# Nine slots for the expert weights, with the low parts written over them, and another order of the places, in a two-layer diffusion backbone with experts

### What is the reference?

```python
def moe_ffn(h, w_router, b_router, w_gate, w_up, w_down):
    ...
    aff = jax.nn.sigmoid((tok @ w_router).astype(jnp.float32))
    ...
    e_idx = g_sel[:, None] * EXPERTS_PER_GROUP + lax.top_k(in_group, TOP_K)[1]
    w_sel = jnp.take_along_axis(aff, e_idx, axis=1)
    w_sel = w_sel / jnp.sum(w_sel, axis=-1, keepdims=True)
    ...
    xs = tok_pad[row_tok].reshape(n_blk, EXPERT_BLOCK, D_MODEL)

    def expert_block(args):
        xb, e = args
        hb = jax.nn.silu(xb @ w_gate[e]) * (xb @ w_up[e])
        return hb @ w_down[e]

    ys = lax.map(expert_block, (xs, blk_expert)).reshape(n_rows, D_MODEL)
    out = jnp.zeros((n_tok + 1, D_MODEL), ys.dtype).at[row_tok].add(ys * row_w[:, None].astype(ys.dtype))
    return out[:n_tok].reshape(shape)

def reference(x, c, ctx, ...):
    ...
    for l in range(DEPTH):
        last = l == DEPTH - 1
        ...
        hl = modulate(rms_norm(xl, norm_mix[l]), sh1, sc1)
        ...
        pl = hl @ w_in[l]
        xl = xl + g1 * mix_tokens(pl, kc, vc, (rows, cols), *mixer_weights)
        if not last:
            xc = xc + cg1 * mix_tokens(pc, kc, vc, None, *mixer_weights)
        h2l = modulate(rms_norm(xl, norm_ffn[l]), sh2, sc2)
        xl = xl + g2 * moe_ffn(h2l, w_router, b_router, *experts)
        if not last:
            h2c = modulate(rms_norm(xc, norm_ffn[l]), csh2, csc2)
            xc = xc + cg2 * moe_ffn(h2c, w_router, b_router, *experts)
    return rms_norm(xl, norm_final)
```

### Which lines change?

The low part of a quarter is written over the quarter itself, so the ring's twelve halves become nine slots and three high parts. Raw slots 6 to 8 lie where the low parts were. A slot is free again once the products of its quarter are done, at full and 64-slot places alike, and the turns from 180 on use six slots, so that each layer ends as the mixers' loads need it. Each layer keeps its number of full and 64-slot places (10 and 6, 9 and 7), but their order changes. Semaphores of the branch for experts with over 128 rows are merged; that part is cut here.

```diff
@@ -29,7 +29,8 @@
 HALF = SLOT // 2
-N_RAW, N_SPLIT = 6, 3
+N_RAW, N_HIGH, N_SLOT = 6, 3, 9
+SLOT_TURNS = 180
 N_BANK = 7
 MOD_BANK = 7
 EARLY_BANK = 5
@@ -39,7 +40,7 @@
 FEW = 64
 TOKENS = 4 * P
 NOBODY = 1 << 20
-KINDS = ["WW" + "WNWNWN" * 2 + "WW", "WW" + "NW" * 6 + "NW"]
+KINDS = ["WW" + "NW" * 6 + "WW", "WWNN" + "WN" * 5 + "WW"]
 FIXED = {0: 0, 1: 1, NE - 1: 2}
 W_OFF = {"q": 0, "kv": 512, "f": 768, "v": 1280, "x1": 1792, "x2": 2304, "ga": 2816, "gf": 3840, "gh": 4864}
 ROWS_PER_PART = 64
@@ -134,6 +135,16 @@
 def splits_before(l, n):
     return sum(wide_quarter(i, k) for i in range(l + 1) for k in range(n if i == l else PER_LAYER))
+
+
+def slot_of(n):
+
+    return n % N_SLOT if n < SLOT_TURNS else n % N_RAW
+
+
+def users(i, n):
+
+    return [m for m in range(n) if slot_of(m) == i]
 def used_after(l, n):
@@ -426,7 +437,7 @@
             slot_at[key] = (s, 16 * loads[2 * s])
             n_mix += 1
         base_loads.append(list(loads))
-        loads = [x + PER_LAYER // N_RAW for x in loads]
+        loads = [x + len(users(i, PER_LAYER)) for i, x in enumerate(loads)]
@@ -551,8 +562,8 @@
         def parts(name, shape, at):
             return nc.alloc_sbuf_tensor_at(name, shape, F32R, offset=at)
-        w_hi = parts("w_hi", [P, N_SPLIT, HALF], ring_at + 4 * M)
-        w_lo = parts("w_lo", [P, N_SPLIT, HALF], ring_at + 4 * (M + N_SPLIT * HALF))
+        w_hi = parts("w_hi", [P, N_HIGH, HALF], ring_at + 4 * M)
+        w_lo = parts("w_lo", [P, N_HIGH + N_SLOT, HALF], ring_at)
         hexpT_hi = parts("hexpT_hi", [P, 2, KB, P], hT_at)
         hexpT_lo = parts("hexpT_lo", [P, 2, KB, P], hT_at + 4 * 2048)
         xsT_hi = parts("xsT_hi", [P, 2, KB, P], mixed_at + 4 * 2048)
@@ -780,8 +792,17 @@
                 return o_hi[:, (q + 2) % 4, :]
             return m_hi[:, q, :]
+        def place_of(i):
+
+            return i if i < N_RAW else i + N_HIGH
+
         def raw(i):
-            return ring[:, i * HALF:(i + 1) * HALF]
+            return ring[:, place_of(i) * HALF:(place_of(i) + 1) * HALF]
+
+        def loaded_at(l, n):
+
+            i = slot_of(n)
+            return slot_loaded[i], 16 * (base_loads[l][i] + len(users(i, n)) + 1)
         EXPERT_CHUNKS = (("w_exp_gate", 0), ("w_exp_up", 0), ("w_exp_gate", 1), ("w_exp_up", 1),
                          ("w_exp_down", 0), ("w_exp_down", 1))
@@ -926,23 +947,20 @@
                         stands[e] = sp.value_load(of_rank[0:1, r:r + 1], min_val=0, max_val=NE - 1)
                     return stands[e]
-                def free_after(n):
-
-                    if wide_quarter(l, n):
-                        return lo_done, splits_before(l, n) + 1
-                    return w_used, used_after(l, n)
-
                 def load(e, p):
                     n = stream(e, p)
-                    i = n % N_RAW
-                    if n < N_RAW:
-                        wait_place(i)
-                        if i // 2 == 2:
+                    i = slot_of(n)
+                    if n < N_SLOT:
+                        if i < N_RAW:
+                            wait_place(i)
+                        if i // 2 >= 2:
                             sp.wait_ge(mm_done, DONE[("o", l, 1, tokens_of(l)[-1])])
+                        if i >= N_RAW:
+                            sp.wait_ge(dve_took, TAKEN[("o", l, 1, tokens_of(l)[-1])])
                     else:
-                        sp.wait_ge(*free_after(n - N_RAW))
+                        sp.wait_ge(w_used, used_after(l, users(i, n)[-1]))
                     sp.dma_start(raw(i).rearrange("p (k n) -> p k n", k=2),
                                  quarter_w(l, EXPERT_W[p // 4], expert_in(e if p < 8 else e - 1), p % 4))\
                         .then_inc(slot_loaded[i], 16)
@@ -953,7 +971,7 @@
                 for p in range(8, PER_EXPERT):
                     load(NE, p)
                 for i in range(N_RAW):
-                    owner[i] = free_after(PER_LAYER - N_RAW + i)
+                    owner[i] = (w_used, used_after(l, users(i, PER_LAYER)[-1]))
                 o = over[l]
                 sp.wait_ge(routed, 4 * l + 4)
@@ -1595,22 +1612,20 @@
                         logits(l, T[k - 2])
                     if k:
                         transposed(l, T[k - 1])
-                loaded = base_loads[l]
                 def high(e, p):
                     n = stream(e, p)
                     if not wide_quarter(l, n):
                         return
-                    i = n % N_RAW
-                    act.wait_ge(slot_loaded[i], 16 * (loaded[i] + n // N_RAW + 1))
-                    if n < N_SPLIT:
+                    act.wait_ge(*loaded_at(l, n))
+                    if n < N_HIGH:
                         act.wait_ge(dve_took, TAKEN[("o", l, 1, T[-1])])
                     else:
-                        held = [m for m in range(n % N_SPLIT, n, N_SPLIT) if wide_quarter(l, m)]
+                        held = [m for m in range(n % N_HIGH, n, N_HIGH) if wide_quarter(l, m)]
                         act.wait_ge(w_used, used_after(l, held[-1]))
-                    nc.scalar.activation(w_hi[:, n % N_SPLIT, :], raw(i), ACT.Copy).then_inc(hi_done, 1)
+                    nc.scalar.activation(w_hi[:, n % N_HIGH, :], raw(slot_of(n)), ACT.Copy).then_inc(hi_done, 1)
                 nc.scalar.activation(c_raw[:, 1, l:l + 1], c_raw[:, 1, l:l + 1], ACT.Sigmoid)
                 high(0, 0)
@@ -1719,7 +1734,7 @@
                         t.then_inc(o["he"], 1)
                     act.wait_ge(o["d"], OVER_BLOCKS[l] * NE)
                 if l + 1 < DEPTH:
-                    act.wait_ge(lo_done, splits_before(l, PER_LAYER))
+                    act.wait_ge(w_used, (l + 1) * PER_LAYER)
                     for _ in split_high(("in", l + 1, "v")):
                         pass
                     for g in (2, 3):
@@ -2334,7 +2349,7 @@
                     if not wide_quarter(l, n):
                         return
                     dve.wait_ge(hi_done, splits_before(l, n) + 1)
-                    TT(w_lo[:, n % N_SPLIT, :], raw(n % N_RAW), w_hi[:, n % N_SPLIT, :].bitcast(F32),
+                    TT(w_lo[:, place_of(slot_of(n)), :], raw(slot_of(n)), w_hi[:, n % N_HIGH, :].bitcast(F32),
                        ALU.subtract).then_inc(lo_done, 1)
                 low(0, 0)
@@ -3085,14 +3100,14 @@
                     n0 = stream(e, p)
                     pe.wait_ge(lo_done, splits_before(l, n0) + 1)
-                    i = n0 % N_SPLIT
+                    i, at = n0 % N_HIGH, place_of(slot_of(n0))
                     for k in range(2):
                         kk = 2 * (p % 4) + k
                         first = p % 4 == 0 and k == 0
                         for n in range(2):
                             cols = slice(k * D + n * CH, k * D + (n + 1) * CH)
                             mm(bk[n][:, :], hi[:, par, kk, :], w_hi[:, i, cols], first, False)
-                            mm(bk[n][:, :], hi[:, par, kk, :], w_lo[:, i, cols], False, False)
+                            mm(bk[n][:, :], hi[:, par, kk, :], w_lo[:, at, cols], False, False)
                         for n in range(2):
                             cols = slice(k * D + n * CH, k * D + (n + 1) * CH)
                             ins = mm(bk[n][:, :], lo[:, par, kk, :], w_hi[:, i, cols], False, p % 4 == 3 and k == 1)
@@ -3101,14 +3116,13 @@
                 def product_few(b, few, e, p, par):
                     n0 = stream(e, p)
-                    i = n0 % N_RAW
-                    pe.wait_ge(slot_loaded[i], 16 * (base_loads[l][i] + n0 // N_RAW + 1))
+                    pe.wait_ge(*loaded_at(l, n0))
                     for k in range(2):
                         kk = 2 * (p % 4) + k
                         for n in range(2):
                             rows = slice(FEW * n, FEW * (n + 1))
                             ins = nc.tensor.matmul(b[rows, :], few[:, par, kk % 4, kk // 4, :],
-                                                   raw(i)[:, k * D + n * CH:k * D + (n + 1) * CH], start=kk == 0,
+                                                   raw(slot_of(n0))[:, k * D + n * CH:k * D + (n + 1) * CH], start=kk == 0,
                                                    stop=kk == KB - 1, tile_position=(0, FEW * n))
                     ins.then_inc(w_used, 1)...
```

More of the change, by code:

```diff
@@ L416, in hybrid_kernel @@
                         ("o", l, n, last)))
-    slot_at, loads, base_loads, n_mix = {}, [0] * N_RAW, [], 0
+    slot_at, loads, base_loads, n_mix = {}, [0] * N_SLOT, [], 0
     for l in range(DEPTH):
@@ L619, in hybrid_kernel @@
                       for l in range(DEPTH)]
-        slot_loaded = [sem(f"slot_loaded{i}") for i in range(6)]
+        slot_loaded = [sem(f"slot_loaded{i}") for i in range(N_SLOT)]
         const_loaded = sem("const_loaded")
@@ L710, in hybrid_kernel @@
         got_ready = sem("got_ready")
+        got_again = sem("got_again")
         combined = sem("combined")
@@ L719, in hybrid_kernel @@
         out_stored = sem("out_stored")
```

(17 more changed lines are left out.)

### What did one profiled run look like?

How to read it: one execution, slowest core, us unless ns; L and a number is a source line. 1 busy time by engine, 2 the same in 40 slices (tenths; PEclk the granted TensorE clock), 3 DMA queues, 4 the chain that set the end, 5 groups by cost and what they waited for, 6 DMA issues and landing times.

```text
span 1987.7 us, 22491 instructions
## 1 busy us (share of the span) xinstructions
PE 1838.9 (93%) x8664; PEld 1308.0 (66%) x8664; DVE 1338.3 (67%) x1527; ACT 847.4 (43%) x939; POOL 223.6 (11%) x260
## 2 busy tenths in 40 slices
PE   7999999999999899889989998999998898889886
PEld 3788657778888556545657587677885466546654
DVE  4776679998689546534657888787795456445656
ACT  2324613324357435523555454344374345433543
POOL 3000110102032011101010200000020110011000
PEclk9999999999999999999999999999999999999998
DMA  9766426657389999999999778196699999999995
GB/s 349 268 231 238 133 73 214 250 201 282 139 302 387 385 382 394 395 390 379 398 403 397 258 262 270 37 329 222 249 350 363 380 392 400 396 384 390 392 401 213
DMA packets 179901, 610.26 MB, mean 307 GB/s; under 512 B 17000, under 2 KB 19252, under 8 KB 172752
## 3 DMA queue, kind: packets, MB, share of 16 engines
q1 hardware_dynamic: 150648, 503.62, 67.0%
q0 software_dynamic: 26192, 100.40, 14.4%
q10 hardware_dynamic: 2952, 4.77, 0.7%
HBM read 593.78 MB, written 27.33 MB: 312 GB/s over the span
## 4 chain that ended last, share of the span: by engine, by line
PE 70%; DVE 12%; DMA 12%; ACT 3%; issue 2%; SPq 1%; POOL 0%; ACTq 0%; DVEq 0%; POOLq 0%
PE bank L2626 58%; PE bank L3110 8%; DMA ring<-in_w_exp_down_dram 7%; DVE work L1758 4%; PE bank L2636 3%; DVE w_lo L1758 2%; DMA work<-hp_dram 2%; DVE ring L1758 2%; ACT w_hi L1613 2%; DVE m_lo L1758 1%; DMA ring<-in_w_mod_dram 1%; PE bank L2899 1%; DMA work<-in_w_mod_dram 1%; DMA x<-in_ctx_dram 1%; DVE work L2143 1%
## 5 line engine op out<-in xcount | busy, mean ns | idle before, releaser
L1758 DVE TENSOR_TENSOR w_lo<-ring,w_hi 128x2048 fp32r<-128x2048 f32 x228 | 519.5, 2290 | 303.3 <-ACT w_hi L1613 302.6
L1613 ACT ACTIVATE w_hi<-ring 128x2048 fp32r<-128x2048 f32 x228 | 436.9, 1918 | 268.0 <-DMA ring<-in_w_exp_down_dram 135.0
L1335 ACT ACTIVATE m_hi<-ring 128x1024 fp32r<-128x1024 f32 (+1 forms) x128 | 130.0, 1031 | 264.8 <-PE bank L2626 220.1
L2626 PE MATMUL bank<-w_hi,xsT_hi 128*128 128x512 f32 x608 | 237.9, 391 | 3.6 <-DVE w_lo L1758 1.7
L2626 PE MATMUL bank<-w_lo,xsT_hi 128*128 128x512 f32 x608 | 236.9, 390 | 0.0
L3110 PE MATMUL bank<-ring,mixed 128*64 128x512 f32 x832 | 187.3, 596 | 21.7 <-DMA ring<-in_w_exp_up_dram 21.7
L2626 PE MATMUL bank<-w_hi,hexpT_hi 128*128 128x512 f32 x304 | 133.7, 440 | 66.6 <-DVE w_lo L1758 66.6
L2626 PE MATMUL bank<-w_hi,xsT_lo 128*128 128x512 f32 x608 | 187.4, 389 | 0.0
L1758 DVE TENSOR_TENSOR m_lo<-ring,m_hi 128x1024 fp32r<-128x1024 f32 (+1 forms) x128 | 148.8, 1188 | 56.3 <-ACT m_hi L1335 54.7
L2626 PE MATMUL bank<-m_lo,hT_hi 128*128 128x512 f32 (+1 forms) x496 | 186.3, 376 | 0.0
L2626 PE MATMUL bank<-m_hi,hT_hi 128*128 128x512 f32 (+1 forms) x448 | 170.4, 380 | 6.6 <-DVE m_lo L1758 4.7
(11 more groups left out here) (322 smaller groups left out, 2812.2 us busy)
## 6 DMA issues: line engine op xcount, KB each, us to landing
ring<-in_w_exp_gate_dram SPq DMA_DIRECT2D x128, 1024.0 KB, 8.8
ring<-in_w_exp_up_dram SPq DMA_DIRECT2D x128, 1024.0 KB, 8.7
ring<-in_w_exp_down_dram SPq DMA_DIRECT2D x128, 1024.0 KB, 9.0
ring<-in_w_in_dram SPq DMA_DIRECT2D x44, 1024.0 KB, 7.1
work<-in_w_mod_dram POOLq DMA_DIRECT2D x40, 1024.0 KB, 5.6
work<-hp_dram SPq DMA_DIRECT2D x54, 256.0 KB, 4.6
work<-mod_dram POOLq DMA_DIRECT2D x8, 1024.0 KB, 9.7
ring<-in_w_out_dram SPq DMA_DIRECT2D x8, 1024.0 KB, 5.3
```

What stands on the lines that cost most here:

```text
L1335: nc.scalar.activation(high_of(key, q)[:, 0:n], ring[:, cols], ACT.Copy).then_inc(split_hi, 1)
L1613: nc.scalar.activation(w_hi[:, n % N_SPLIT, :], raw(i), ACT.Copy).then_inc(hi_done, 1)
L1758: return nc.vector.tensor_tensor(o, a, b, op)
L2626: return nc.tensor.matmul(o, a, b, start=first, stop=last)
```

### What were the times without the change?

| | before |
|---|---|
| kernel, median of 3 | 1989.77 us (1986.02 to 1989.84) |
| profiled execution | 1989.35 us, span 1987.7 us |
| TensorE busy (PE) | 1838.9 us, 93% |
| VectorE busy (DVE) | 1338.3 us, 67% |
| ScalarE busy (ACT) | 847.4 us, 43% |
| moved by DMA | 610.26 MB, mean 307 GB/s |
| granted TensorE clock | 0.977 |

### Faster or slower?

Faster: a run takes 1.4% less time than it did.

The kernel takes 1959.28 us (median of 4 runs, 1958.36 to 1963.86) against 1989.46 us before: ratio 0.9857, 95% interval 0.9838 to 0.9876, about 30 us less. The profiled execution took 1963.86 us.

The account below looks back on a forecast made before the run. The prediction took DMA transfers at 394 GB/s to bound both expert phases. Gains of 4 us at each of two layer starts and 1 us elsewhere, less 1 us, made 8 us: 1982 us, range 1973 to 1990.

Parts of the forecast that it names:

- 394 GB/s was DMA's pace: Both expert phases: transfers, not TensorE, set the pace at 394 GB/s, so a 1 MB quarter takes 2.66 us.
- only gaps in the share count: Expert phases: the change can gain only where DMA has gaps, such as 6.7 us idle at layer 0's start.
- 4 us back at each layer's start: Start of each layer's experts: 4 us regained, the lead of one split, and kept to the end.
- the 8 us that were to come from the starts: Starts of both layers' experts: 4 us regained at each.
- a part that had been put at 1 us: Everywhere other than the layers' starts: a gain of about 1 us.
- a load at a full place can go 4.2 us earlier: Full places: the load hangs on the product nine quarters back itself, 4.2 us earlier at the same depth.
- the depth behind 64-slot places is a small term: Behind 64-slot places: depth grows from six to nine, with no gain of its own beside about 1 us elsewhere.
- the order of the places brings nothing: Expert phases: the order of full and 64-slot places changes no bytes, so it can only matter in DMA's gaps.
- the last turns on six slots cost 1 us: Last twelve turns: six slots again, and the next layer's first loads wait for products, costing 1 us.
- the rival, that DMA runs dry there: Both ends: DMA runs dry, three 2.66 us loads lost at layer 1's end, about 1996 us; slower given 0.12.

### Why was the prediction wrong?

The prediction was faster by 8 us (1982 us, range 1973 to 1990). The direction was right; the kernel gained 30 us, outside the range.

**The main cause of the gain** is that the DMA engines no longer run short of issued loads at the 64-slot places and at the ends of full places. In a long window of each expert phase they move 406 and 405 GB/s instead of 391 and 390, and from its first product to its last the two phases together take 27.4 us less, of the 30 measured. The kernel before shows how the rate hangs on the loads that are issued and not yet landed: between 640 and 1040 us, the 11 windows of 5 us with about two such loads moved 338 GB/s on average, the 34 with about three 393, and the 16 with about five 412. With the nine slots alone, in the old order, the kernel took 1955.3 us against 1988.6; with the new order alone, and six slots, it took 1990.6 us. With eight slots in place of nine it took 1963.8 us.

**That 394 GB/s was DMA's pace, and everything behind the start runs at it: the step that failed.** A mean over 40 us beside a share of 1.01 was read as engines that could do no more. Windows of 5 us in the same stretch show 409 to 410 GB/s in some and 350 to 379 in others, with shares of 0.97 to 1.00 in the slow ones: the share hardly shows a thin queue. The Trainium skill, page "Perfetto Trace Analysis", section "Identifying the Most-Contended Engine", says to judge DMA by the bandwidth it reaches, as occupancy over 16 engines misleads. This trace agrees: 339 GB/s stood beside a share of 0.96 between 785 and 790 us, and 410 beside 1.03 between 765 and 770 us. The Trainium skill, page "DMA: Bandwidth & Descriptors", section "Where 436 GB/s comes from", puts the ceiling on the side of SBUF at 435 GB/s, and the measured 410 lies below it; it also says that for transfers between HBM and SBUF the side of HBM binds, at about 358 GB/s. This kernel, on one core, moved 410, so that bound does not hold here and the measurement decides.

**That only gaps in the share count, 4 us back at each layer's start: wrong in place.** With nine slots and early release on the first 18 quarters of each layer and the old waits behind them, the kernel took 1991.9 us against 1988.0. None of the 8 us that were to come from the starts arrives. At the starts the transfers did not set the pace: the products of a layer's first twenty quarters took 56.0 and 55.7 us before and 55.5 and 55.8 us after, though the loads came earlier, and what lead the loads had was gone behind the first 64-slot place. The gain is made behind the starts, in a part that had been put at 1 us.

**That a load at a full place can go 4.2 us earlier: right, and not enough.** Within full places a load was issued 4.5 us (median) after the product nine quarters back before the change, and 0.02 us after it. With this release but six slots behind 64-slot places, the kernel took 1988.0 us. The reason is in the ring: at a 64-slot place the kernel puts nothing into the high and low buffers, so the kernel before had six quarters to look ahead where a full place had nine. There a load was issued 5.2 us (median) after the product nine quarters back, against 0.02 us after the change. SyncE's queue shows it. Before the change it issued loads at 775.0, 778.3 and 780.5 us and the next at 786.1 us, and DMA fell to 323 GB/s:

```profile
780.46 0.37 SPq L946 DMA_DIRECT2D ring<-in_w_exp_gate_dram  x1
786.13 2.09 SPq L946 DMA_DIRECT2D ring<-in_w_exp_gate_dram  x2
```

```profile
782.00:786.00 4.00, 4.00 (x20) 2.16 (x20) 1.29 (x2) 0.00 (x0) 0.00 (x0) 1.00 1.02 410
786.00:790.00 4.00, 4.00 (x26) 1.95 (x24) 1.08 (x2) 1.57 (x3) 0.00 (x0) 1.00 0.95 323
790.00:794.00 4.00, 4.00 (x22) 1.41 (x20) 0.91 (x2) 0.00 (x0) 0.00 (x0) 1.00 1.00 331
```

**That the depth behind 64-slot places is a small term: wrong.** It had no term of its own, only a share of the 1 us put at everything behind the starts. With that depth and the old release at full places the kernel took 1973.0 us against 1988.6, half of the gain; without the depth there is none.

**That the order of the places brings nothing: right.** Alone it gave a ratio of 1.0008 (0.9993 to 1.0023).

**That the last turns on six slots cost 1 us, and the rival, that DMA runs dry there: seen, and without a cost.** Between 1900 and 1920 us the kernel after moves 294 and 229 GB/s, while TensorE is busy all 20 us. The products of the last twelve quarters of a layer took 34.4 and 33.8 us; in the kernel with the new order alone, which frees its slots already after the split there, they took 34.4 and 33.9 us. From the last product of the first layer's experts to the first of the second's it took 333.8 us, and 335.3 us before the change. The rival's own sum does not come out either: three loads of 2.66 us on top of 1989.8 us are 1998 us, not 1996.

### What carries over to other kernels?

Read DMA's rate in windows shorter than one turn of the pipeline and compare it with the best short window of the same kernel; a share near 1 does not say that the engines are fed. Where a stream passes stages of unequal buffer use, look first at the stage with the fewest free slots: here the earlier release elsewhere was worth nothing until that stage was mended. A lead gained once was lost at the next place where the loads ran out; what acted in each turn added up.

### What was not expected of the hardware?

With nine slots the issue of a load, 0.37 us in nearly all cases, takes far longer in some (59 of 384 took over 0.55 us), up to 5.96 us; before, the longest at these loads was 0.55 us. With eight slots the longest was 4.39 us. At each of the twelve longest of the kernel after, at least six loads were issued and not yet landed. From the start of each, over its length and at least 4 us, DMA moved 406 to 419 GB/s at eleven of them, and 356 GB/s at the longest, at 548.6 us. Why the issue is held up was not tried. The distribution over the whole kernel after (min, median, max in ns):

```profile
L964 SPq DMA_DIRECT2D ring<-in_w_exp_gate_dram x128: 367/378/5959, 540.2 to 1885.1; - x128
L964 SPq DMA_DIRECT2D ring<-in_w_exp_up_dram x128: 368/373/5130, 544.3 to 1895.2; - x128
L964 SPq DMA_DIRECT2D ring<-in_w_exp_down_dram x128: 367/373/3382, 594.3 to 1926.1; - x128
```
